# Layer 1's heads in three passes of rounded parts, modulation sums spread anew, and the first feed-forward's rests moved to VectorE

## The diff under test

Layer 1's input products go from one float32 product to three passes. The modulated activations are written as a rounded part and a rest, 256 columns at a time; the weights are rounded on ScalarE, with the rests on VectorE or GpSimd; the value products are made feature by token and then turned by four transposes. The first three tiles of layer 1 are multiplied together, column block by column block. Modulation sums: each head of layer 0 has 6 instead of 8, the output product 4 instead of 6, the up stage of layer 0 takes 22 (0 before), the down stage keeps 22, and each head of layer 1 has 2 instead of 5. The rests of layer 0's up stage move from GpSimd to VectorE. In both down stages the last three weight tiles are multiplied bank by bank, so that each bank's residual can follow as its bank ends; in layer 0 the mean's products are put between them. At the start of the second network the input is split behind each residual, and the first three weight tiles are rounded ahead and multiplied column block by column block. Some reloads of ScalarE's function table are dropped. The rounded pairs of the first tiles get places of their own.

```diff
-        ada_tiles(8 * i + 6, 8 * i + 7, 8 * i, 8 * i + 1)
+        ada_tiles(6 * i + 4, 6 * i + 5, 6 * i, 6 * i + 1)
...
-        ada_tiles(8 * i + 2, 8 * i + 3, 8 * i + 4, 8 * i + 5)
+        ada_tiles(6 * i + 2, 6 * i + 3)
...
-            tile(("up", layer, j), f"up{layer}", j, "rest_pool" if layer == 0 else "rest", "up", layer, j)
+            tile(("up", layer, j), f"up{layer}", j, "rest", "up", layer, j)
+            if layer == 0 and j % 2:
+                ada_tiles(28 + j // 2)
...
-                ada_tiles(38 + j)
+                ada_tiles(50 + j)
...
+        for s in range(4):
+            tile(("odd", i, s), "odd", 4 * i + s, "rest_pool" if odd_on_pool(i, s) else "rest", "odd", i, s)
+            if s == 1:
+                ada_tiles(72 + 2 * i, 73 + 2 * i)
...
-        sc.preload_act_table_set("natural_log_exp_and_others")
+        if m == (0, 0):
+            sc.preload_act_table_set("natural_log_exp_and_others")
...
-        dve_ada(8 * i + 4)
-        dve_ada_bias(8 * i, 8)
+        dve_ada_bias(6 * i, 6)
...
-            if layer and FIRST <= j + 2 < 2 * FB:
+            if FIRST <= j + 2 < 2 * FB:
...
+            if layer == 0 and g:
+                dve_ada(28 + fb, 1)
...
-            if layer == 0 and FIRST <= j + 2 < 2 * FB:
-                pool_rest(("up", layer, j + 2), pair((j + 2) % PAIRS), up_free(layer, j + 2))
...
+        def block(j, e):
             wh, wl = (v3(x, 128) for x in pair(j % PAIRS))
             hi, lo = (x[:, 0:n] for x in HID_T[j % 4])
-            if j == 0:
-                te.wait_ge(*at("convolved", layer, 2 * FB - 1))
+            b = BANK[e][:, 0:n]
+            te.matmul(b, wh[:, e, :], hi, start=j == 0, stop=False)
+            te.matmul(b, wh[:, e, :], lo, start=False, stop=False)
+            ins = te.matmul(b, wl[:, e, :], hi, start=False, stop=j == FB - 1)
+            if e == KD - 1:
+                ins.then_inc(*mark("product", "down", layer, j))
+            elif j == FB - 1:
+                ins.then_inc(*mark("product", *down_bank(layer, e)))
...
+        for j in range(FB - 3):
+            ready(j)
             for e in range(KD):
-                b = BANK[e][:, 0:n]
-                te.matmul(b, wh[:, e, :], hi, start=j == 0, stop=False)
-                te.matmul(b, wh[:, e, :], lo, start=False, stop=False)
-                ins = te.matmul(b, wl[:, e, :], hi, start=False, stop=j == FB - 1)
-            ins.then_inc(*mark("product", "down", layer, j))
+                block(j, e)
+        for j in (FB - 3, FB - 2):
+            ready(j)
+        for e in range(3):
+            block(FB - 3, e)
+            block(FB - 2, e)
+        ready(FB - 1)
+        for e in range(KD):
+            if e >= 3:
+                block(FB - 3, e)
+                block(FB - 2, e)
+            block(FB - 1, e)
+            if layer == 0 and e >= 3:
+                pe_down_mean(e - 3)
...
+                if e == 0:
+                    for x in range(ODD_FIRST):
+                        act_round(first_odd(x), pair_first_odd(x), [at("hidden_rest", 0, FB - 8)])
...
+            for k in range(KD):
+                sc.wait_ge(*at("residual", "down", 1, k))
+                sc.activation(xhi(k), xk(k), ACT.Copy).then_inc(*mark("x_rounded", 0, k))
...
+            ve.wait_ge(*at("product", *down_bank(layer, e)))
...
+            if layer and e >= 2:
+                x_rest(e - 2)
...
+    def pe_odd_product(i, s, bank, lo, n):
+        pe_product3(("odd", i, s), odd_pair(i, s), bank, n, odd_hi(lo, n), odd_lo(lo, n),
+                    "rest_pool" if odd_on_pool(i, s) else "rest")
...
+    def act_odd_h():
+        act_rsqrt((1, 0), TOK)
+        for k, s, cols in odd_parts():
+            sc.wait_ge(*at("scaled", "odd", k, s))
+            sc.activation(ODD_HI[:, cols], FULL_ODD[:, cols], ACT.Identity,
+                          bias=mod(1, 0, s)[:, k:k + 1]).then_inc(*mark("h_rounded", "odd", k, s))
...
+        def rest(k, s, cols):
+            ve.wait_ge(*at("h_rounded", "odd", k, s))
+            ve.scalar_tensor_tensor(ODD_LO[:, cols], FULL_ODD[:, cols], mod(1, 0, s)[:, k:k + 1],
+                                    ODD_HI[:, cols].bitcast(F32), ALU.add, ALU.subtract).then_inc(
+                *mark("h_rest", "odd", k, s))
+        for x, (k, s, cols) in enumerate(parts):
+            ve.scalar_tensor_tensor(FULL_ODD[:, cols], xv[:, k, 256 * s:256 * s + 256], GAIN[:, s * KD + k:s * KD + k + 1],
+                                    RS[:, 256 * s:256 * s + 256], ALU.mult, ALU.mult).then_inc(*mark("scaled", "odd", k, s))
+            if x >= 2:
+                rest(*parts[x - 2])
...
+    def pe_turn_values(key, bank):
+        te.wait_ge(*at("copied", *key))
+        for t in range(4):
+            ins = te.transpose(bank[:, 128 * t:128 * t + 128], VFM[:, 128 * t:128 * t + 128], ident)
+        ins.then_inc(*mark("turned", *key))
...
     def pe_odd_pre():
-        te.wait_ge(*at("residual", "down", 0, 3))
-        pe_product(("odd_pre", 0), BANK[1], TOK, hk(0, TOK), lambda k: shifted(1, k))
-        pe_product_tokens(("odd_pre", 1), BANK[2], TOK, hk(0, TOK))
+        for x in range(ODD_FIRST):
+            te.wait_ge(*at("rest_pool", *first_odd(x)))
+        for k in range(KD):
+            te.wait_ge(*at("h_rest", "odd", k, 1))
+            for x in range(ODD_FIRST):
+                lo, n = (CTX, SEQ) if x == 2 else (0, TOK)
+                wh, wl = (v3(w, 128)[:, k, :] for w in pair_first_odd(x))
+                hi, rest, bank = odd_hi(lo, n)(k), odd_lo(lo, n)(k), BANK[ODD_BANKS[x]][:, 0:n]
+                te.matmul(bank, wh, hi, start=k == 0, stop=False)
+                te.matmul(bank, wh, rest, start=False, stop=False)
+                ins = te.matmul(bank, wl, hi, start=False, stop=k == KD - 1)
+                if k == KD - 1:
+                    ins.then_inc(*mark("product", *first_odd(x)))
+        pe_odd_product(0, 1, BANK[7], CTX, SEQ)
         pe_norm(KEY1, u1, BANK[3], TOK)
+        pe_turn_values(("odd_pre", 1), BANK[2])
...
     def pe_odd(i):
         glob, near = units1(i, 0), units1(i, 1)
-        pe_product(("odd", i, 0), BANK[6], SEQ, hk(256, SEQ))
-        pe_product(("odd", i, 1), BANK[7], SEQ, hk(256, SEQ))
+        if i:
+            pe_odd_product(i, 0, BANK[6], CTX, SEQ)
+            pe_odd_product(i, 1, BANK[7], CTX, SEQ)
...
-        pe_product(("odd", i, 2), BANK[4], TOK, hk(0, TOK))
+        pe_odd_product(i, 2, BANK[4], 0, TOK)
...
-        pe_product_tokens(("odd", i, 3), BANK[6], TOK, hk(0, TOK))
+        pe_odd_product(i, 3, BANK[6], 0, TOK)
...
+        pe_turn_values(("odd", i, 3), BANK[6])
...
         act_square(("odd", i, 0), u1, BANK[6], SEQ)
+        act_odd_round(i, 3)
...
+        act_odd_round(i + 1, 0)
         act_exps(glob)
+        act_odd_round(i + 1, 1)
         sc.wait_ge(*at("product", "odd", i, 3))
+        sc.activation(VFM, BANK[6], ACT.Copy).then_inc(*mark("copied", "odd", i, 3))
+        act_exps(near[0:2])
+        sc.wait_ge(*at("turned", "odd", i, 3))
         sc.activation(v2, BANK[6], ACT.Copy).then_inc(*mark("v2_copied", i))
-        act_exps(near[0:2])
+        act_odd_round(i + 1, 2)
...
-        dve_ada(60 + 5 * i, 3)
+        dve_ada(72 + 2 * i)
+        if i == 3:
+            dve_ada_bias(72, 8)
+        dve_odd_rest(i, 3)
         dve_norm(("odd", i, 0), BANK[6], SEQ, gq1[:, 0:1], q1, u1)
-        dve_ada(63 + 5 * i)
-        if i == 3:
-            dve_ada_bias(60, 20)
         dve_rope(("odd", i), ROPE1, BANK[5], u3)
         dve_norm(("odd", i, 1), BANK[7], SEQ, gq1[:, 1:2], q2, u2)
         dve_norm(("odd", i, 2), BANK[4], TOK, v(V_NA + 1), k2, u1)
         dve_maxima(glob)
+        dve_odd_rest(i + 1, 0)
         dve_probs(glob)
+        dve_odd_rest(i + 1, 1)
...
+    def pe_first_a():
+        for n in range(A_FIRST):
+            te.wait_ge(*at("rest_pool", "a", 0, n))
+        for k in range(KD):
+            te.wait_ge(*at("x_rest", 0, k))
+            for n in range(A_FIRST):
+                wh, wl = (v3(w, 128)[:, k, :] for w in a_pair(0, n))
+                bank = a_bank(0, n)[:, 0:SEQ]
+                if k == 0:
+                    te.wait_ge(*at("residual", "down", 1, n))
+                te.matmul(bank, wh, xhi(k), start=k == 0, stop=False)
+                te.matmul(bank, wh, xlo(k), start=False, stop=False)
+                ins = te.matmul(bank, wl, xhi(k), start=False, stop=k == KD - 1)
+                if k == KD - 1:
+                    ins.then_inc(*mark("product", "a", 0, n))
...
-            sc.wait_ge(*at("residual", "down", 1, KD - 1))
             sc.preload_act_table_set("exp_and_others")
-            round_tile(0, 0)
-            act_split_x(0, lambda k: at("residual", "down", 1, k))
-            round_tile(0, 1)
-            round_tile(0, 2)
```

More of the change, by code:

```diff
@@ L144, in wout_tiles @@
         for b in range(KD):
-            if layer == 0 and b in (0, 2, 4):
-                ada_tiles(32 + b, 33 + b)
+            if layer == 0 and b in (0, 2):
```

(150 more changed lines are left out.)

56 lines of the change are left out of this document (31 added, 25 removed).

## The program it belongs to

```python
def modulate(x, g, shift, scale):
    return rms_norm(x, g) * (1 + scale) + shift

for l in range(2):                                   # first network
    mod_l = split(silu(c) @ ada_w[l] + ada_b[l], 6)      # ada_w[l]: 1024 x 6144
    mod_c = split(silu(c_ctx) @ ada_w[l] + ada_b[l], 6)
    hl = modulate(x_lat, norm_g[l, 0], mod_l[0], mod_l[1])
    hc = modulate(x_ctx, norm_g[l, 0], mod_c[0], mod_c[1])
    mix = even_mixer(hc, hl, ...) if l == 0 else odd_mixer(hc, hl, ...)
    x = x + mod[2] * (mix @ w_out[l])
    x = x + mod[5] * conv_ffn(modulate(x, norm_g[l, 1], mod[3], mod[4]), ...)

def odd_mixer(hc, hl, w_in, ...):                    # layer 1
    cq_l, ck_l, cv_l, nq_l, nk_l, nv_l = split_cols(hl @ w_in, ODD_SPLITS)
    cq_c, ck_c, cv_c, nq_c, nk_c, nv_c = split_cols(hc @ w_in, ODD_SPLITS)
    # global attention on c*, neighbourhood attention on n*

def conv_ffn(h, w_up, conv_w, conv_b, w_down):       # 1024 -> 5632, 2816 -> 1024
    u = conv3(h @ w_up) + conv_b
    gate, val = split(u, 2)
    return (silu(gate) * val) @ w_down

def mixer_a(x, w_in, ...):                           # start of the second network
    h = x @ w_in                                     # 1024 -> 10240
```

## Baseline

| what | before |
|---|---|
| time, median of 3 (lowest to highest) | 1775.49 us (1774.39 to 1776.03) |
| the profiled execution: its time / its span | 1770.85 / 1769.6 us |
| busy TensorE (matmul) | 1638.8 us, 93% of the span |
| busy VectorE / ScalarE / GpSimd | 963.8 / 647.9 / 467.9 us |
| chain that ended last, by engine | TensorE 84%, VectorE 9%, ScalarE 3%, issue 2% |
| modulation sums on VectorE: 80 tiles, two operations each | 1261 ns and 1260 ns |
| rounding of a weight tile on ScalarE, 196 of them | 1053 ns each |
| rest of a weight tile on VectorE / on GpSimd | 1371 / 2405 ns each |

### Its profile

The page is one execution under the profiler, slowest core; times in us unless marked ns, Lnnn a source line. Parts: engine busy times, 40 slices in busy tenths (PEclk is TensorE's granted clock), DMA queues, the critical chain, the costliest instruction groups (busy, mean ns, idle before and its releaser), DMA issues.

```text
span 1769.6 us, 24218 instructions
## 1 busy us (share of the span) xinstructions
PE 1638.8 (93%) x9336; PEld 1314.4 (74%) x9336; DVE 963.8 (54%) x1906; ACT 647.9 (37%) x1229; POOL 467.9 (26%) x384
## 2 busy tenths in 40 slices
PE   7999999889999989989899899879999999999888
PEld 5555555358888878846567899878899998878777
DVE  4488888542222277557664788554555444233821
ACT  2442333043333332233333555443444444134511
POOL 1012201015555500022320111015555555013401
PEclk9999999999999999999999999999999999999999
DMA  9334323313222255424432455443444344325131
GB/s 350 113 119 143 103 101 120 131 71 107 96 95 96 95 169 196 159 65 156 148 126 96 155 185 182 155 148 120 132 140 145 134 133 130 125 85 182 60 125 36
DMA packets 63825, 231.16 MB, mean 131 GB/s; under 512 B 7408, under 2 KB 8432, under 8 KB 63456
## 3 DMA queue, kind: packets, MB, share of 16 engines
q1 hardware_dynamic: 60800, 218.65, 36.8%
q0 software_dynamic: 2192, 6.29, 1.1%
q10 hardware_dynamic: 720, 4.68, 0.7%
HBM read 228.55 MB, written 1.05 MB: 130 GB/s over the span
## 4 chain that ended last, share of the span: by engine, by line
PE 84%; DVE 9%; ACT 3%; issue 2%; DMA 1%; POOL 1%; SPq 0%; DVEq 0%; ACTq 0%; POOLq 0%
PE ps L232 17%; PE ps L250 10%; PE ps L251 10%; PE ps L252 10%; PE ps L1193 4%; PE ps L1194 4%; PE ps L1195 4%; PE ps L1623 3%; PE ps L724 3%; PE ps L240 3%; PE ps L714 2%; PE ps L617 2%; PE ps L294 1%; PE ps L1440 1%; PE ps L379 1%
## 5 line engine op out<-in xcount | busy, mean ns | idle before, releaser
L259 ACT ACTIVATE weights_rounded<-ring 128x1024 fp32r<-128x1024 f32 x196 | 205.0, 1053 | 108.2 <-PE ps L1195 108.2
L250 PE MATMUL ps<-h_hi,weights_rounded 128*128 128x512 f32 (+1 forms) x656 | 222.0, 338 | 5.0 <-POOL weights_rest L271 2.9
L251 PE MATMUL ps<-h_lo,weights_rounded 128*128 128x512 f32 (+1 forms) x656 | 221.6, 338 | 0.0
L252 PE MATMUL ps<-h_hi,weights_rest 128*128 128x512 f32 (+1 forms) x656 | 221.5, 338 | 0.0
L265 DVE TENSOR_TENSOR weights_rest<-ring,weights_rounded 128x1024 fp32r<-128x1024 f32 x128 | 175.3, 1371 | 76.2 <-ACT weights_rounded L259 76.1
L271 POOL TENSOR_TENSOR weights_rest<-ring,weights_rounded 128x1024 fp32r<-128x1024 f32 x68 | 163.4, 2405 | 162.7 <-ACT weights_rounded L259 162.7
L232 PE MATMUL ps<-h,ring 128*128 128x512 f32 (+1 forms) x496 | 197.9, 556 | 7.1 <-DVE h L470 7.1
L232 PEld LDWEIGHTS ps<-h,ring 128*128 128x128 f32 x496 | 95.6, 195 | 100.6 <-issue 92.6
L1164 DVE SCALAR_TENSOR_TENSOR scratch<-ps,vectors,scratch 128x510 f32<-128x510 f32 (+1 forms) x88 | 54.1, 615 | 194.6 <-ACT scratch L1124 194.4
L250 PEld LDWEIGHTS ps<-h_hi,weights_rounded 128*128 128x128 f32 x656 | 125.6, 191 | 18.7 <-POOL weights_rest L271 3.3
L1124 ACT ACTIVATE scratch<-ps,vectors 128x512 f32<-128x512 f32 (+1 forms) x88 | 59.1, 672 | 209.6 <-PE ps L252 199.1
(11 more groups left out here) (281 smaller groups left out, 3400.6 us busy)
## 6 DMA issues: line engine op xcount, KB each, us to landing
ring<-in_up SPq DMA_DIRECT2D x88, 512.0 KB, 3.5
ring<-in_ada_rest SPq DMA_DIRECT2D x80, 512.0 KB, 3.5
ring<-in_a_in SPq DMA_DIRECT2D x80, 512.0 KB, 3.5
ring<-in_down SPq DMA_DIRECT2D x44, 512.0 KB, 3.5
ring<-in_even SPq DMA_DIRECT2D x20, 512.0 KB, 3.7
ring<-in_ada_first SPq DMA_DIRECT2D x16, 512.0 KB, 8.7
ring<-in_wout SPq DMA_DIRECT2D x16, 512.0 KB, 3.5
ring<-in_odd SPq DMA_DIRECT2D x16, 512.0 KB, 4.8
```

Of the source, the lines that this page charges most:

```text
L250: te.matmul(bank[:, 0:n], wh[:, k, :], hi(k), start=k == 0, stop=False)
L251: te.matmul(bank[:, 0:n], wh[:, k, :], lo(k), start=False, stop=False)
L252: ins = te.matmul(bank[:, 0:n], wl[:, k, :], hi(k), start=False, stop=k == KD - 1)
L259: sc.activation(pair[0], place(*key), ACT.Copy).then_inc(*mark("rounded", *key))
```

## Forecast, written ahead of the run

The prediction took TensorE to bound the kernel nearly everywhere the change acts. Its terms, 9 + 10 + 6 + 14 = 39 us saved, gave 1736 us, range 1718 to 1754.

## Timing with the edit

About level: a run takes 0.34% less time than it did.

The changed kernel takes 1770.08 us (median, 1767.72 to 1770.81) against 1775.85 us before (1774.39 to 1777.42): a ratio of 0.9966, 95% interval 0.9954 to 0.9978. That is 5.8 us of the 39 that were forecast.

A forecast was written before the change was run, and what follows sets the result against it.

The forecast's parts named there:

- Layer 0's heads: First network's layer-0 heads: two of eight modulation sums leave VectorE's chain, winning back TensorE's gaps, about 2.5 us a head, 9 in all.
- The up stage: Layer 0's up stage: VectorE's two rests, one sum and four convolution steps fit, 8.2 of 10.9 us a pair; no change.
- The risk named for a slower end: Up stage: VectorE holds convolutions behind sums waiting for tiles, 2.5 us a pair, 55 in all, 1791 us; slower: 0.04.
- Down stage into layer 1: From the down stage's last product into layer 1's head 0: shorter first part and faster first tiles, together 10 us.
- a quicker end of the down stage: Last product to heads' first product: per-bank residuals, woven mean products and no table load save some 4 us.
- 6 us there: Layer 1's first products: three tiles by columns at VectorE's pace and a shorter product after them bring 6 us.
- Layer 1's heads: Heads of layer 1: cheaper products gain 3.9 us, of which 1.5 us a head is counted, 6 in all.
- The waits for rotation and weighing: Layer 1's heads: rotation ends no earlier when the key product does; ScalarE's rounding and second copy delay the weighing.
- Start of the second network: Second network's start, 16 us with 1.42 of TensorE: splitting inside the down stage and early weights bring 14 us.

## Afterwards

### Why the prediction was wrong

The forecast was 1736 us, in a range of 1718 to 1754; the change gave 1770.08. The main cause is the weight rests of the new three-pass tiles: subtractions whose two operands lie in SBUF, done by VectorE and GpSimd at moments when one of them stops the other or stands in TensorE's path. With the rests of layer 1's heads left out, and those of the six tiles behind the two down stages replaced by a clear, while TensorE did all its new products, the kernel took 1738.41 us. So the forecast's sum is nearly what the change is worth without the price of these rests, and that price was the term left out: 27 to 32 us, since this run also has two operations of ScalarE in other places in each of layer 1's heads, and these two moves, together with VectorE's rests put later, gave 1765.39 us with nothing left out, 4.7 less than the changed kernel. That the sum then comes so close is in part luck: by stretches of that run's trace, the steps gave 6.9 us of 9, 6.9 of 10, 8.7 of 6 and 13.8 of 14.

- **Layer 0's heads, 9 us forecast.** Held in the main: 7.8 us, and 4.8 to 8.0 over the traces of the changed kernel and its variants, which share these heads. Two modulation sums fewer in each head came back only as far as TensorE's gaps of 3 us a head allowed; a head went from 57.9 to 55.2 us.
- **The up stage, no change forecast.** Held for its length: 229 us before, 227.5 after. The risk named for a slower end, convolutions stuck behind sums, did not come about. But the last sum and its bias stand on VectorE ahead of the down stage's first rest, the sum's second operation takes 2.17 us there beside GpSimd's gate product, and TensorE's wait grew from 5.7 to 7.9 us.
- **Down stage into layer 1, "together 10".** This step failed: from layer 0's output product to the first scores of layer 1's first head, 2 us were lost (0.5 to 4.1 over five traces with these rests). The forecast has 4 us for a quicker end of the down stage, but no term for the three rests that GpSimd makes just then. While they ran, VectorE's last sum and bias took 8.9 us instead of 2.8, the first residual came late, TensorE waited 5.4 us and the next 14 us ran at a mean clock of 0.85. So from the down stage's first product to the heads' first the time rose from 136.4 to 140.6 us, although the handover itself, from the last weight product, fell from 14.4 to 7.9. With GpSimd clearing those tiles it took 132.7 us, 3.7 less than before and near the 4 forecast, and the whole stretch gained 6 us. The 4 that still miss go, by the trace alone, to that longer wait at the down stage's start and to the part from the heads' first product to the first scores. The forecast had 6 us there; it fell from 36.9 to 32.7, and TensorE waits 1.9 us in it for a normalisation that stands on VectorE behind two sums and a rest (787 to 794 us).
- **Layer 1's heads, "1.5 us a head, 6 in all".** This step failed and turned round: 9.6 us lost. The waits for rotation and weighing were foreseen; VectorE's two rests inside the softmax (1.2 us each) were not counted, and neither was the clock. By the trace, they and the late value copy give TensorE a single wait of 3.8 us in each of the first three heads; in the second, the 5 us after it ran at half speed, and these heads took 40 to 44 us at a clock of 0.87 to 0.96. Copying the values earlier alone gave 1769.34 us; moving VectorE's rests and ScalarE's last rounding back alone 1773.57, both 1765.39. Leaving the rests out, with the value copy early and that rounding late, gave 1747.37 us, heads of 36.4 to 38.1, and 7.1 us gained over the four heads where 6 were forecast. VectorE's rests and GpSimd's one per head were left out together, so no run separates them. The changed kernel's own trace points to VectorE's: beside GpSimd's rest the copies from PSUM keep their 0.69 us, VectorE's multiplications by a scalar take at most 0.65 us as without any rests, and no wait of TensorE there is put down to GpSimd's rest.
- **Start of the second network, 14 us forecast.** The mechanism was right and its size off: 8.0 us. Splitting behind each residual did remove the 14.8 us that TensorE waited there before, but GpSimd's rests for the first three tiles fell on VectorE's last rests of the down stage (3.37 us instead of 1.23), and TensorE's waits there went from 5.0 to 8.8 us. With the clear in their place the way from layer 1's output product to the second network's first scores gained 15.0 us.

The same kind of mistake is in three of five steps: a rest was left out of the sum where it costs. In the two handovers VectorE's operations were priced as undisturbed, without asking what GpSimd does in the same microseconds; in the heads VectorE's own rests stand in a path that was counted without them.

### What to carry to other kernels

Moving a product to more, cheaper passes moves work to the engines that prepare its operands; price that work at the moment where it will run, not by the engine's mean busy share. Before putting an elementwise operation on GpSimd "for free", look at what VectorE does in the same microseconds: here, two operations with two operands in SBUF took turns. And where TensorE's waits are short and scattered, beware of additions that join them into one long one: here a wait of 3.8 us was followed by 5 us at half clock.

### What the runs showed of the hardware

VectorE's operations with two operands in SBUF stood still while GpSimd read for a subtraction of its own: 1.22 us became 3.42, and 0.20 became 2.22. A GpSimd clear of the same tiles stopped nothing. The Trainium skill says so in "SBUF — State Buffer", section "Who interferes with whom": a VectorE instruction with two SBUF inputs contends with a GpSimd instruction that reads SBUF, not with one that only writes it. The traces agree, for accumulating sums as well as for plain subtractions. Four multiplications of one tensor in SBUF by a scalar per partition were slowed as well, to 3.30 us from 1.83, beside a GpSimd rest.

It works both ways. In the up stage of the changed kernel GpSimd's gate product took 2.14 us, against 1.29 before, and VectorE's second sum operation 2.19 us against 1.22 for the first; it cost nothing there, as VectorE was busy for 178 of the stage's 227.5 us and the stage kept its length. VectorE's convolution steps, with one input from PSUM and one from SBUF, took 0.75 us both beside GpSimd's rests before and without them after.

The clock did not follow the longest wait alone: with the rests of layer 1's heads left out, TensorE waited at most 1.4 us at a time in the second head, as before the change, and yet the head's granted clock was 0.96, where it had been 1.00. With the six tiles cleared as well, the second head ran at 1.00 and the third at 0.96, again with no wait over 1.4 us. What decides between these two is open.
